# Twelve of sixteen input blocks through the seven products of a two-by-two scheme, not eight

## The edit

`SP_TILES`, the blocks in a quarter's height, goes from 4 to 6. So twelve of the sixteen blocks pass through the seven products, in three parts of two blocks (21 "m" slots for 14), and four are plain (4 "r" slots for 8). The step's table has 42 slots, two of them halves, where it had 38; the first step's has 38, two of them halves, where it had 34. The left sums are gathered earlier and kept in part elsewhere (the fourth takes the place of activations that are no longer read), the fourth weight quarter comes through the ring of four plain buffers and no longer through `raw`, the other three quarters have a semaphore for each part, and the tables' order is new. A few single places follow: vpad's zero padding, which now holds the last part of a field for a time, is written again, and the loads of the gate's tiles follow the new order.

```diff
-SP_TILES = 4
-LATE = (("d", 2, 0), ("m", 2, 0), ("d", 2, 1), ("m", 2, 1), ("d", 2, 2), ("d", 2, 3),
-        ("m", 4, 0), ("r", 0, 0), ("m", 4, 1), ("r", 0, 1), ("r", 0, 2), ("r", 0, 3),
-        ("m", 3, 0), ("r", 1, 0), ("m", 3, 1), ("r", 1, 1), ("r", 1, 2), ("r", 1, 3))
-FIRST = (("m", 1, 0), ("m", 1, 1), ("d", 0, 0), ("d", 0, 1), ("m", 5, 0), ("d", 1, 0), ("m", 5, 1), ("d", 1, 1),
-         ("m", 7, 0), ("m", 6, 0), ("m", 7, 1), ("d", 0, 2), ("d", 0, 3), ("m", 6, 1), ("d", 1, 2), ("d", 1, 3)) + LATE
-STEP = (("m", 1, 0), ("e", 3, 0), ("m", 1, 1), ("e", 3, 1), ("m", 5, 0), ("e", 3, 2), ("m", 5, 1), ("e", 3, 3),
-        ("d", 0, 0), ("m", 6, 0), ("d", 0, 1), ("m", 6, 1), ("d", 0, 2), ("d", 0, 3),
-        ("d", 1, 0), ("m", 7, 0), ("d", 1, 1), ("m", 7, 1), ("d", 1, 2), ("d", 1, 3)) + LATE
+SP_TILES = 6
+SP_PARTS = SP_TILES // 2
+LATE = (("m", 2, 0), ("d", 2, 0), ("m", 2, 1), ("d", 2, 1), ("m", 2, 2), ("d", 2, 2),
+        ("m", 4, 0), ("d", 2, 3), ("m", 4, 1), ("r", 0, 0), ("m", 4, 2), ("r", 0, 1),
+        ("m", 3, 0), ("r", 1, 0), ("m", 3, 1), ("r", 1, 1), ("m", 3, 2))
+FIRST = (("m", 1, 0), ("m", 1, 1), ("d", 0, 0), ("m", 1, 2), ("d", 0, 1), ("m", 5, 0), ("d", 1, 0), ("m", 5, 1),
+         ("d", 1, 1), ("m", 5, 2), ("m", 6, 0), ("m", 6, 1), ("m", 7, 0), ("d", 0, 2), ("m", 6, 2), ("d", 0, 3),
+         ("m", 7, 1), ("d", 1, 2), ("m", 7, 2), ("d", 1, 3, 0), ("d", 1, 3, 1)) + LATE
+STEP = (("m", 1, 0), ("e", 3, 0), ("m", 1, 1), ("e", 3, 1), ("m", 1, 2), ("e", 3, 2), ("m", 5, 0), ("e", 3, 3),
+        ("m", 5, 1), ("d", 0, 0), ("m", 5, 2), ("d", 0, 1), ("m", 6, 0), ("d", 1, 0), ("m", 6, 1), ("d", 1, 1),
+        ("m", 6, 2), ("d", 0, 2), ("m", 7, 0), ("d", 0, 3), ("m", 7, 1), ("d", 1, 2), ("m", 7, 2),
+        ("d", 1, 3, 0), ("d", 1, 3, 1)) + LATE
 END = (("e", 3, 0, None), ("e", 3, 1, None), ("e", 3, 2, None), ("e", 3, 3, None),
        ("d", 0, 0, None), ("d", 0, 1, None), ("d", 1, 0, 0), ("d", 1, 0, 1), ("d", 1, 1, 0), ("d", 1, 1, 1),
        ("d", 2, 0, None), ("d", 2, 1, None), ("d", 0, 2, None), ("d", 0, 3, None), ("d", 1, 2, None), ("d", 1, 3, None),
@@ -54,12 +57,13 @@
 LOADS = 24
 LOADS_LAYER = 46 * 4
 SUMS = (5, 6, 7, 4)
-FIELD = {1: 0, 5: 0, 6: 0, 4: 0, 7: 1, 3: 2, 2: 3}
-COMBO = {5: 0, 6: 1, 7: 2, 3: 3}
+FIELD = {1: 0, 5: 0, 6: 0, 4: 0, 7: 1, 3: 2}
+LAST_USE = {4: 0, 7: 1, 3: 2}
+COMBO = {5: 0, 6: 1, 7: 2}
...
-HI0, HI0_END, HIDDEN1, HI1, HI1_FIRST, HI1_END = 6, 4, 3, 12, 11, 12
+HI0, HI0_END, HIDDEN1, HI1, HI1_FIRST, HI1_END = 8, 4, 3, 15, 13, 12
...
-    def __init__(self, slots):
+    def __init__(self, slots, single_loads=False):
         self.slots = tuple((s + (None,))[:4] for s in slots)
-        plain = [s[:3] for s in self.slots if s[0] != "m"]
-        self.loads = tuple(dict.fromkeys(plain))
-        self.load = tuple(None if s[0] == "m" else self.loads.index(s[:3]) for s in self.slots)
+        keys = [None if s[0] == "m" and s[1] != 2 else s if single_loads else s[:3] + (None,) for s in self.slots]
+        self.loads = tuple(dict.fromkeys(key for key in keys if key is not None))
+        self.load = tuple(None if key is None else self.loads.index(key) for key in keys)
...
-            if i == max(n - 3, 0 if user is None else self.at("m", user, part)):
+            if i == (self.at("m", 2, part) if of == 4 else max(n - 3, 0 if user is None else self.at("m", user, part))):
                 out.append(n)
         return out
 
 
-FIRST, STEP, END = Table(FIRST), Table(STEP), Table(END)
+FIRST, STEP, END = Table(FIRST, True), Table(STEP, True), Table(END)
...
+    return t.at("r", 0, 1) + SLOTS
...
-        whole = pl[:, 0:2, :, :].rearrange("p a c n -> p (a c n)").rearrange("p (k t) -> p k t", t=2 * P)
-        combos = pl[:, 2:4, :, :].rearrange("p a c n -> p (a c n)").rearrange("p (s k t) -> p s k t", s=4, t=P)
+        whole = pl[:, 1:4, :, :].rearrange("p a c n -> p (a c n)").rearrange("p (k t) -> p k t", t=2 * P)
+        a11, a12, a21, a22 = (whole[:, k:k + SP_TILES, t:t + P] for t in (0, P) for k in (0, SP_TILES))
+        s1, s2, s3, s4 = a22, a11, a21, a12
+        raw_tiles = raw[:, :, :, :].rearrange("p q c n -> p (q c) n")
+        last_part_tiles = vpad[:, :, :].rearrange("p c n -> p (c n)")[:, 0:2 * NB].rearrange("p (c n) -> p c n", c=2)
+
+        def field_part(f, part):
+
+            i = f * SP_TILES + 2 * part
+            return raw_tiles[:, i:i + 2, :] if i < 4 * TILES else last_part_tiles
...
+            def field(layer, k, f, part):
+
+                row, col = (SP_TILES if f == 2 else 0) * P + part * 2 * P, NB if f else 0
+                col = (k + 1) * 2 * NB + col if row or f else 2 * (NB * k) + 2 * NB
+                nc.sync.dma_start(field_part(f, part), t_in["mlp_w1"][layer][row:row + 2 * P, bass.ds(col, NB)]
+                                  .rearrange("(c r) n -> r c n", r=P)).then_inc(field_ready[f][part], 16)
...
+                    free = freed(layer, k, i) + (t.slots[i][:2] == ("m", 2))
...
+                    if kind == "m" and of in LAST_USE:
+                        sp.wait_ge(slot_lo, free)
+                        if then is not END:
+                            field(layer, k + 1, LAST_USE[of], part)
...
+                plain(layer, 0, 0)
+                for q in range(TILES):
+                    if q == 1:
                         stage_early(Result(up, 0))
-                    if f == 2:
-                        for n in range(4):
-                            if n == 0:
-                                sp.wait_ge(combo_ready, layer + 1)
+                    if q == 3:
+                        sp.wait_ge(combo_ready, 2 * layer + 2)
+                        for n in range(1, 4):
                             plain(layer, 0, n)
-                    sp.wait_ge(lo_ready, HALVES * (up.b + 1) + 2 * f + 2)
-                    field(layer, 0, f)
-                    if f == 1:
+                    sp.wait_ge(lo_ready, HALVES * (up.b + 1) + 2 * q + 2)
+                    for i in (4 * q, 4 * q + 2):
+                        field(layer, 0, i // SP_TILES, i % SP_TILES // 2)
+                    if q == 1:
                         take_back(Result(up, 0))
+                field(layer, 0, 2, SP_PARTS - 1)
...
+                if of == 3:
+                    return X[u][0][:, t, P:2 * P], X[u][1][:, t, P:2 * P]
                 if of in COMBO:
-                    return s_hi[:, COMBO[of], t, :], s_lo[:, COMBO[of], t, :]
-                k, s = (t if of == 1 else TILES + t), (slice(P, 2 * P) if of == 4 else slice(0, P))
+                    i = COMBO[of] * SP_TILES + t
+                    return (s_hi[:, i, :], s_lo[:, i, :]) if i < 3 * SP_TILES - 1 else s3_end
+                k, s = (t if of == 1 else SP_TILES + t), (slice(P, 2 * P) if of == 4 else slice(0, P))
...
+                                t = 2 * SP_TILES + t
                                 mm = three(acc[:, 2 * of + m, :], X[u][0][:, t, s], X[u][1][:, t, s], w, c,
-                                           False, part == 3 and c == 1, True)
+                                           False, part == 1 and c == 1, True)
...
+                    if e == 1:
+                        act.wait_ge(combo_sum, 2 * layer + 1)
+                        for i, src in enumerate((s1, s2)):
+                            nc.scalar.activation(s_hi[:, i * SP_TILES:(i + 1) * SP_TILES, :], src, ACT.Copy).then_inc(combo_hi, 1)
+                    if e == 2:
+                        nc.scalar.activation(s_hi[:, 2 * SP_TILES:, :], s3[:, 0:SP_TILES - 1, :], ACT.Copy).then_inc(combo_hi, 1)
+                        nc.scalar.activation(s3_end[0], s3[:, SP_TILES - 1, :], ACT.Copy).then_inc(combo_hi, 1)
+                    if e == 6:
+                        act.wait_ge(combo_sum, 2 * layer + 2)
+                        act.wait_ge(half_used, HALVES * (up.b + 1) + SP_PARTS)
+                        nc.scalar.activation(X[u][0][:, 0:SP_TILES, P:2 * P], s4, ACT.Copy).then_inc(combo_hi, 1)
...
+                b21 = pl[:, t.load[t.at("m", 2, part)] % 4, :, :]
...
-                def combine(e):
-                    if e == 1:
-                        dve.wait_ge(operand_ready, 2 * prev.o + 4)
+                def gather(e):
+                    if e == 0:
+                        dve.wait_ge(operand_ready, 2 * prev.o + 6)
                         if layer == 0:
                             dve.wait_ge(emb_stored, 16 * 2 * BLOCKS)
-                        steps.mark(nc.vector.tensor_tensor(whole, X[u][0][:, 0:8, :].bitcast(F32),
-                                                           X[u][1][:, 0:8, :].bitcast(F32), ALU.add))
+                        steps.mark(nc.vector.tensor_tensor(whole, X[u][0][:, 0:2 * SP_TILES, :].bitcast(F32),
+                                                           X[u][1][:, 0:2 * SP_TILES, :].bitcast(F32), ALU.add))
+
+                def combine(e):
+                    if e == 0:
                         steps.wait()
```

(82 more changed lines are left out.)

30 lines of the change are left out of this document (11 added, 19 removed).

## The program it belongs to

```python
def squared_relu_mlp(u, w1, w2):
    hdn = jnp.square(jax.nn.relu(jnp.einsum("bsd,df->bsf", u, w1)))
    return jnp.einsum("bsf,fd->bsd", hdn, w2)

for i in range(DEPTH):                      # DEPTH = 2
    u = rmsnorm(h, norm_mix[i])
    h = h + mixer(u)                        # conformer module, then short gated convolution
    h = h + squared_relu_mlp(rmsnorm(h, norm_mlp[i]), mlp_w1[i], mlp_w2[i])   # 2048 x 8192, 8192 x 2048
    h = h + per_layer_embedding(h, p[i], norm_ple[i], ple_w_proj[i], ple_w_gate[i])
```

## Baseline

| | |
|---|---|
| time, median of 3 (lowest to highest) | 2232.65 us (2230.52 to 2233.39) |
| the profiled execution's own time | 2228.94 us |
| its span | 2227.2 us |
| granted TensorE clock, mean | 0.998 of full speed |
| TensorE busy | 2204.0 us (99%), 10152 matmuls |
| VectorE busy | 1720.9 us (77%), 1897 instructions |
| ScalarE busy | 1243.1 us (56%), 1542 instructions |
| GpSimd busy | 156.9 us (7%) |
| HBM | 464.62 MB read, 37.75 MB written, 226 GB/s over the span |

### Profiler output for the unedited kernel

The page is one execution under the profiler, slowest core; times in us unless marked ns, Lnnn a source line. Parts: engine busy times, 40 slices in busy tenths (PEclk is TensorE's granted clock), DMA queues, the critical chain, the costliest instruction groups (busy, mean ns, idle before and its releaser), DMA issues.

```text
span 2227.2 us, 29440 instructions
## 1 busy us (share of the span) xinstructions
PE 2204.0 (99%) x10152; PEld 1832.7 (82%) x10152; DVE 1720.9 (77%) x1897; ACT 1243.1 (56%) x1542; POOL 156.9 (7%) x183
## 2 busy tenths in 40 slices
PE   8999999999999999999999999999999999999998
PEld 7998688888888888887888888888888888888876
DVE  6999868787787787767766667688877877877676
ACT  5666656556556556456744444565564554654565
POOL 3888000000000000000000000000000000000000
PEclk9999999999999999999999999999999999999999
DMA  9544498768677677688876777777776776776783
GB/s 341 171 152 152 140 317 245 242 210 243 222 212 242 219 216 236 223 230 256 236 251 194 244 239 218 251 237 253 214 239 219 216 235 218 224 227 224 232 263 139
DMA packets 499528, 503.56 MB, mean 226 GB/s; under 512 B 261040, under 2 KB 299120, under 8 KB 498416
## 3 DMA queue, kind: packets, MB, share of 16 engines
q1 hardware_dynamic: 497600, 499.71, 72.3%
q10 hardware_dynamic: 1696, 1.67, 0.2%
q0 software_dynamic: 144, 1.05, 0.1%
HBM read 464.62 MB, written 37.75 MB: 226 GB/s over the span
## 4 chain that ended last, share of the span: by engine, by line
PE 75%; DVE 4%; DMA 3%; ACT 1%; issue 1%; SPq 1%; DVEq 0%; ACTq 0%
PE acc L711 14%; PE acc L713 13%; PE acc L712 13%; PE acc L678 7%; PE acc L680 7%; PE acc L679 7%; PE tp L711 4%; PE tp L713 4%; PE tp L712 4%; DMA pT<-staged 2%; DVE wlo L1559 1%; DMA staged<-prows 1%; SPq L430 1%; DVE prows L1473 1%; DVE wlo L1388 1%
## 5 line engine op out<-in xcount | busy, mean ns | idle before, releaser
L1044 ACT ACTIVATE whi<-pl 128x1024 fp32r<-128x1024 f32 x372 | 386.5, 1049 | 303.1 <-PE acc L713 207.0
L1559 DVE TENSOR_TENSOR wlo<-pl,whi 128x1024 fp32r<-128x1024 f32 x372 | 442.8, 1205 | 142.5 <-ACT whi L1044 137.1
L1388 DVE TENSOR_TENSOR wlo<-raw,whi 128x1024 fp32r<-128x1024 f32 x248 | 296.4, 1220 | 128.7 <-ACT whi L939 125.3
L939 ACT ACTIVATE whi<-raw 128x1024 fp32r<-128x1024 f32 x248 | 255.8, 1054 | 198.2 <-PE acc L680 186.4
L1044 ACT ACTIVATE whi<-raw 128x1024 fp32r<-128x1024 f32 x196 | 207.3, 1058 | 184.6 <-PE acc L713 121.7
L1559 DVE TENSOR_TENSOR wlo<-raw,whi 128x1024 fp32r<-128x1024 f32 x196 | 238.5, 1219 | 54.8 <-ACT whi L1044 51.1
L678 PE MATMUL acc<-whi,b_hi 128*128 128x512 f32 x672 | 262.4, 390 | 2.1 <-DVE wlo L1388 1.6
L679 PE MATMUL acc<-wlo,b_hi 128*128 128x512 f32 x672 | 261.5, 389 | 0.0
L680 PE MATMUL acc<-whi,b_lo 128*128 128x512 f32 x672 | 261.5, 389 | 0.0
L711 PE MATMUL acc<-whi,a_hi 128*128 128x512 f32 x596 | 232.3, 390 | 0.6 <-DVE wlo L1559 0.6
L711 PE MATMUL acc<-whi,b_hi 128*128 128x512 f32 x596 | 232.2, 390 | 0.7 <-DVE wlo L1559 0.7
(11 more groups left out here) (218 smaller groups left out, 4049.7 us busy)
## 6 DMA issues: line engine op xcount, KB each, us to landing
pl<-in_mlp_w SPq DMA_DIRECT2D x368, 512.0 KB, 5.0
raw<-in_mlp_w SPq DMA_DIRECT2D x72, 1024.0 KB, 6.0
raw<-in_sc_w_in SPq DMA_DIRECT2D x48, 1024.0 KB, 6.4
raw<-in_cf_w_pw SPq DMA_DIRECT2D x64, 512.0 KB, 8.7
raw<-in_ple_w_gate SPq DMA_DIRECT2D x32, 1024.0 KB, 7.4
staged<-prows SPq DMA_DIRECT2D x240, 128.0 KB, 3.3
pT<-staged SPq DMA_DIRECT2D x56, 512.0 KB, 5.8
raw<-in_cf_w_pw SPq DMA_DIRECT2D x16, 1024.0 KB, 7.4
```

The lines of the kernel that those rows point to most:

```text
L939: nc.scalar.activation(whi[:, e % SLOTS, :, :], raw[:, e // 2, 2 * (e % 2):2 * (e % 2) + 2, :], ACT.Copy).then_inc(hi_ready, 1)
L1044: nc.scalar.activation(whi[:, ring(parity, i), c, :], source[:, c, :], ACT.Copy).then_inc(slot_hi, 1)
L1388: nc.vector.tensor_tensor(wlo[:, e % SLOTS, :, :], raw[:, e // 2, 2 * (e % 2):2 * (e % 2) + 2, :], whi[:, e % SLOTS, :, :].bitcast(F32), A ...
L1559: nc.vector.tensor_tensor(wlo[:, ring(parity, i), c, :], source[:, c, :], whi[:, ring(parity, i), c, :].bitcast(F32), ALU.subtract).then_i ...
```

## A guess before measuring

TensorE was taken to set the time of a repeated step. From 2232.65 us, 19.0 us came off for fewer matmuls, and 4 us for step waits and 4 us for layer starts were added: 2221 us, range 2212 to 2236.

## Measured

| | before | after |
|---|---|---|
| time, median (lowest to highest) | 2232.3 us (2230.52 to 2233.39), 4 runs | 2262.13 us (2255.24 to 2272.99), 4 runs |
| the profiled execution's own time, span | 2228.94, 2227.2 us | 2272.99, 2271.1 us |
| TensorE matmuls | 10152 | 10068 |
| VectorE busy | 1720.9 us | 1834.1 us |

What follows compares the result with a forecast made beforehand.

Steps and rivals of the forecast that it cites:

- the charge for waits in a repeated step: Repeated steps: new waits of TensorE on VectorE cost 0.3 us a step, 4 us in all.
- the whole gain of 19 us: All 14 steps: six matmuls less, 1.36 us a step, take 19.0 us off the path that sets the end.
- the prediction's own sum: Whole kernel: 2232.65 - 19.0 + 4 + 4 = 2221.6 us.
- VectorE's load: Repeated step: seven more operations add 8.0 us, giving about 75.5 us in a step of 82.9 us, 91%.
- near 90% in both parts of the table: Step's table: the first 25 slots and the last 17 both load VectorE near 90%.
- a lead of four slots: Repeated step: VectorE's lead over TensorE, four slots, should mostly hold.
- its sentence on the other side: Steps and layer starts: VectorE loses its lead, 2 us in each of 14 steps, 5 us a layer, 2251 us; slower 0.12.
- the turn of the hidden result: Every step: one of two places, with the mix, where VectorE at 91% might lose its lead.
- The start of a layer: Each layer's first step and longer gather of left sums: 2 us of new wait a layer, 4 us in all.
- TensorE's 4.7 us of waits in the kernel before: First step of a layer: past waits for low parts, read as a sign that VectorE is tight there.

## Review

### Why the prediction was wrong

**The step that failed: the charge for waits in a repeated step.** The prediction took 1.36 us a step off for six matmuls, charged 0.3 us for new waits of TensorE on VectorE, and forecast 2221 us. The kernel took 2262.13 us (ratio 1.0139, interval 1.0095 to 1.0182). Six matmuls did go, and a repeated step still grew from 84.4 to 85.7 us: the charge should have been 2.6 us, 31 us in the twelve repeated steps of both layers. That alone is more than the whole gain of 19 us. With this and the measured cost at the layers' starts (11.4 us, below) the prediction's own sum gives 2232.65 - 19.0 + 31 + 11.4 = 2256 us, close to the fastest execution (2255.24 us) and to 2257.21 us of a changed kernel whose trace has the same steps and none of the stops described below.

**The main cause is the order of VectorE's work, shown by moving it.** A step is a table of 42 slots, numbered from 0, and each slot is one pair of weight tiles that ScalarE and VectorE split ahead of TensorE. From slot 25's low part on VectorE makes, without a pause, four low parts, two sums of weight quarters, the mix of the corners (four operations that combine the seven products, 2.7 us) and the add of a finished product into `h`, 10.6 us of work, and TensorE waits 0.27 and 1.75 us for the low parts of slots 27 and 28, which lengthens the step by 2.6 us from start to start of its matmuls. With the add moved six slots later, nothing removed, the step took 84.6 us and the kernel 2243.5 us; with the mix split in two as well, the step took 83.7 us, TensorE's waits fell to 0.2 us and the kernel took 2230.7 us (ratio 0.9996, interval 0.9983 to 1.0009). So moving three operations of a step, with nothing removed, takes back the whole loss against the kernel before. It does not bring the forecast gain: the step is still 0.6 us over the 83.1 us of six matmuls less and no new wait, and the layers' starts still cost 7.6 us in that kernel's trace.

**Why the average misled.** The prediction had VectorE's load nearly right: it forecast 75.5 us a step, and 75.1 us were measured. It then held that the load was near 90% in both parts of the table, and that a lead of four slots would ride over the rest. But the lead is counted in slots, and four slots are 10.9 us when they are long and 5.4 us when they are short. Slots 22 to 25 of the new table are all short. VectorE was idle for 2.45 us directly before the bunch, since the ring of four buffers had none free for slot 25's high part until slot 21 was done: idle time that it could not use. The new table also puts each sum of the fourth quarter right behind the low part that shares its plain buffer, where the table before had the sum two slots on, behind the mix and the add. The prediction named this danger in its sentence on the other side (VectorE loses its lead at the turn of the hidden result and at the mix, 2 us of waits a step, 2251 us), and 2.0 us of waits came, at the mix and the add into `h` and not at the turn. It gave a slower kernel a chance of 0.12, too small.

**Not the loads.** ScalarE waits 138 us for plain loads in the kernel after, 27 us before, and 3.1 and 4.8 us close to TensorE's gaps, which invites the reading that the ring of plain parts runs dry. With half the bytes in these loads (one run) the step stayed at 85.6 us and TensorE's waits at 2.0 us. The high part that TensorE's wait hung on had been ready for 5 us.

**The start of a layer: the right mechanism, undersized.** The prediction charged 2 us in each layer for the gather of the activations and the first step, 4 us in all, and 11.4 us came. The gather of 3.35 us stands behind the first low part of a block where VectorE has no lead, and in the first layer TensorE lost 4.9 us there: waits of 1.0, 1.4 and 2.7 us, then 3.4 us at half clock. In the second layer nothing was lost to it. With the gather five low parts later the kernel took 2254.7 us, against 2259.0 us of the unchanged kernel beside it; traces without a stop put the gain at 2.6 us. The first steps took 1.6 and 2.1 us more than before, though they too have six matmuls (1.4 us) less, so they cost 3.0 and 3.5 us. The prediction had also read TensorE's 4.7 us of waits in the kernel before as waits near the first step: they are those of all products outside the steps, 1.4 us of them in the first layer's chunk and none in the second's.

**What the prediction had no term for.** In the profiled execution TensorE stood still twice where the second layer's loop over two steps returns: 2.0 us at the return and 3.3 us five matmuls later, and the next time 1.6 and 4.3 us. The granted clock fell to 1.2 GHz within each second standstill and stayed there for 6.8 us. The two returns cost 7.9 and 9.1 us. The queue that brings code moved 68 packets in that execution, against 50 in the kernel before and in every trace without a stop, and 59 in the one with a single stop: nine for each stop, the first two of them in the 3.3 us ahead of the return. The Trainium skill, on the page "Runtime: NRT & Kernel Launch" under "Instruction fetch mechanics", says that code is refilled in blocks of 16 KiB, that TensorE's instruction store is 128 KiB, and that a taken branch to a target outside the current window of two pages must fetch it before execution goes on. The traces agree with the block (each packet is 16 KB) and with a stall where a return fetches; none of them tests the size of the store. They differ on when: the loop's code takes six packets in a round, more than two, and yet 29 of the 32 returns of this loop in the eight traces fetch nothing. Why a given run has a stop is open. With TensorE's code shifted by 40 instructions four times lay within 1.4 us and the trace had no stop, but four traces with unshifted code had none either. The two stops of the slowest execution, 17 us, are about the spread of 18 us, and stops may well be the 6 us by which the median lies over the sum of 2256 us, though the other three executions have no trace. They do not decide the verdict: the fastest execution took 2255.24 us, and the kernel with half the plain bytes, without a stop, 2257.21 us.

### What to carry to other kernels

When a change makes the units of the fastest engine's work shorter, count the lead of the engine that feeds it in microseconds at each place of the table, not in buffers, and lay the feeding engine's side work against the shortest run of units, not against the mean load. Here the same 75 us of work on the feeding engine cost 0.6 us of an 84 us step when its side work was spread, and 2.6 us when three pieces of it stood together. Read the wait that ends last: a neighbour's long wait for a load, one slot further on, can be harmless.

### What the runs showed of the hardware

The length of a gap alone does not tell whether TensorE's clock falls. Waits of 1.4 and 2.7 us, 8.4 us apart, were followed by 3.4 us at 1.2 GHz in three traces (both of the kernel after, and that with TensorE's code shifted) and left the clock at its full level in three others (with the add into `h` six slots later, with the mix split as well, and with half the bytes in the plain loads). Gaps of 1.75 us in each repeated step never lowered it, while one of 1.79 us, between the two layers' MLPs of the kernel with the add later, was followed by 3.4 us at 1.2 GHz.

A loop whose code is fetched once may be fetched anew at some of its returns: 4.9 to 6.0 us of standstill in two portions, 6.8 us at half clock that begin within the second, 8 to 9 us lost in all, in some executions of one program and not in others. The waits view can put the first portion down to another engine.

A wait in the profile can cost more than its idle time: gaps of 0.27 and 1.75 us added 2.6 us to a step, measured from start to start of the matmuls.
